# RWKV front of a two-layer trunk: decay and rate projected side by side, keys ahead of receptance and values, two wide products moved from GpSimd to VectorE

### What is the reference?

```
xx = shift(h) - h
mixed = h + xx * mu                      # six of them: r, k, v, w, a, g
r, k, v = mixed[:3] @ w_rkv              # 1024 x 1024 each
w_log = -softplus(-(w_dec0 + tanh(xw @ w_dec1) @ w_dec2)) - 0.5      # rank 64
decay = exp(-exp(w_log))
a = sigmoid(a0 + (xa @ a1) @ a2)                                     # rank 64
g = sigmoid(xg @ g1) @ g2                                            # rank 128
kk = normalised(k * k_k)                 # each head of 64 to length 1
k = k * (1 + (a - 1) * k_a)
o = rwkv7_scan(r, decay, k, v, kk, a)    # per token: S = S*w + (S@-kk)(kk*a) + v k;  o = S r
```

### What was edited?

The low-rank step. Decay and rate go in side by side: their first matmuls alternate, decay into partitions 0 to 63 of a bank and rate into 64 to 127, and so do the second ones, which read rows 0 to 63 and 64 to 127 and write two banks (`decay_and_rate`). For that the rate's second weight is loaded to partitions 64 to 127. The gate's first matmuls (`gate_first`) stand between them, its second ones (`gate_second`) move behind the keys and their lengths. VectorE's mixes now run w, a, k, g, r, v.

The order of projections. Keys are projected without interruption, then come the four lengths, the gate's second matmuls and the four key products, and only then receptance and values.

The products. VectorE takes the two 128x2048 products from GpSimd, and runs them behind the two transposes that end the inversion. GpSimd's clearing of `X` now signals by itself, and the transpose into `X` waits for that.

```diff
@@ SP: where the second low-rank weights land @@
-                    srcs = [(wt[0:64, 0:D], t["od_w_dec2"][0]), (wt[0:64, D:2 * D], t["od_a2"][0]),
-                            (wt[:, 2 * D:3 * D], t["od_g2"][0])]
+                    srcs = [(wt[0:64, 0:D], t["od_w_dec2"][0]), (wt[64:P, 0:D], t["od_a2"][0]),
+                            (wt[:, D:2 * D], t["od_g2"][0])]
...
                 elif kind == "la":
-                    sp.wait_ge(lora_full, 3)
+                    sp.wait_ge(lora_full, 2)
                 elif kind == "lb":
-                    sp.wait_ge(proj_full, FULL_LORA)
+                    sp.wait_ge(proj_full, FULL_LORA + 4)
...
@@ GpSimd @@
-            pool.memset(buf(11), 0.0)
-            pool.wait_ge(rw_exp, 4)
-            pool.wait_ge(proj_evac, 26 + 12 + 8)
-            pool.tensor_tensor(AR[:, :, :, 1, :], by_tile(5), by_tile(10), ALU.mult).then_inc(r_ready, 1)
+            pool.memset(buf(11), 0.0).then_inc(kc_ready, 1)
             pool.wait_ge(keys_ready, 2)
             for pr in range(KB):
-                if pr == 1:
-                    pool.wait_ge(r_ready, 1)
-                    pool.tensor_tensor(by_tile(10), AR[:, :, :, 1, :], rwK, ALU.mult).then_inc(r_ready, 1)
...
@@ TensorE @@
+                for k in range(KB):
+                    for i in range(2):
+                        pe.wait_ge(mix_ready, 5 if i else max(4, k // 2 + 1))
+                        mm = pe.matmul(bank[4][low[i], 0:S], first[i][:, k, :], mixed[i][:, k, :],
+                                       start=(k == 0), stop=(k == KB - 1))
+                mm.then_inc(lora_full, 1)
+
+                def decay_and_rate(u):
+                    two_banks = (proj_bank(), proj_bank())
+                    for c in range(2):
+                        d = 2 * u + c
+                        for i in range(2):
+                            mm = pe.matmul(two_banks[i][:, c * S:(c + 1) * S], second[i][:, d * P:(d + 1) * P],
+                                           lora[0][low[i], :], start=True, stop=True)
...
+                pe.wait_ge(lora_evac, 1)
+                decay_and_rate(0)
+                decay_and_rate(1)
+                gate_first()
+                decay_and_rate(2)
+                decay_and_rate(3)
...
-                pe.wait_ge(mix_ready, 7)
+                pe.wait_ge(mix_ready, 6)
                 rkv(0, 0)
-                rkv(0, 1, early_lengths)
-                pe.wait_ge(mix_ready, 8)
-                rkv(1, 0, late_lengths)
+                rkv(0, 1)
+                pe.wait_ge(lora_evac, 2)
+                early_lengths()
+                late_lengths()
+                gate_second()
                 pe.wait_ge(kk_max, 4)
                 for j in range(4):
                     key_products(j)
+                pe.wait_ge(mix_ready, 8)
+                rkv(1, 0)
                 rkv(1, 1)
...
@@ ScalarE, the order of the evacuations @@
-                evac_products(0)
-                evac_products(1)
-                evac_T(rT, 0)
-                evac_products(2)
-                evac_products(3)
+                for u in range(4):
+                    evac_keys(u)
+                for u in range(4):
+                    key_root(u)
+                evac_T(ggT, 0)
+                evac_T(ggT, 4)
+                for j in range(4):
+                    evac_products(j)
...
@@ VectorE @@
-                    i = (3, 4, 5, 1, 0, 2)[n]
+                    i, place = ((3, 0), (4, 1), (1, 0), (5, 1), (0, 1), (2, 0))[n]
...
-                dve.wait_ge(proj_evac, 26 + 4)
+                dve.wait_ge(proj_evac, FULL_IN + 7)
...
+                dve.wait_ge(kc_ready, 1)
+                dve.transpose(X[:, :, 0:32].rearrange("p u c -> p c u"), inner).then_inc(inverted, 1)
+                dve.wait_ge(rw_exp, 4)
+                dve.wait_ge(proj_evac, FULL_LORA + 8)
+                tt_(AR[:, :, :, 1, :], by_tile(5), by_tile(10), ALU.mult).then_inc(r_ready, 1)
                 dve.wait_ge(r_ready, 1)
-                dve.transpose(X[:, :, 0:32].rearrange("p u c -> p c u"), inner).then_inc(inverted, 1)
+                tt_(by_tile(10), AR[:, :, :, 1, :], rwK, ALU.mult).then_inc(r_ready, 1)
```

More of the change, by code:

```diff
@@ L133, in trunk @@
     FULL_LORA = FULL_IN + 12
+    FULL_RANKS = FULL_IN + 8
     USED = [4, 6]
@@ L1198, in _, with gate_first, gate_second @@
                          wa[:, 1024:2048].rearrange("p (k n) -> p k n", k=KB)]
-                second = [wl[0:64, 0:D], wl[0:64, D:2 * D], wl[:, 2 * D:3 * D]]
-                rank = [64, 64, P]
-                for i in range(3):
+                second = [wl[0:64, 0:D], wl[64:P, 0:D], wl[:, D:2 * D]]
+                low = [slice(0, 64), slice(64, P)]
+                for k in range(KB):
[11 more added lines that the diff above has]
+                                           lora[0][low[i], :], start=True, stop=True)
+                            if c:
+                                mm.then_inc(proj_full, 1)
+                def gate_first():
+                    pe.wait_ge(mix_ready, 7)
                     for k in range(KB):
-                        pe.wait_ge(mix_ready, i + 4 if i else k // 2 + 1)
-                        mm = pe.matmul(bank[4][0:rank[i], 0:S], first[i][:, k, :], mixed[i % 2][:, k, :],
+                        mm = pe.matmul(bank[5][:, 0:S], first[2][:, k, :], mixed[1][:, k, :],
                                        start=(k == 0), stop=(k == KB - 1))
                     mm.then_inc(lora_full, 1)
-                    pe.wait_ge(lora_evac, i + 1)
+                def gate_second():
                     for u in range(4):
@@ L1211, in _ @@
                             d = 2 * u + c
-                            mm = pe.matmul(ps[:, c * S:(c + 1) * S], second[i][:, d * P:(d + 1) * P],
-                                           lora[i][0:rank[i], :], start=True, stop=True)
+                            mm = pe.matmul(ps[:, c * S:(c + 1) * S], second[2][:, d * P:(d + 1) * P], lora[1],
+                                           start=True, stop=True)
                         mm.then_inc(proj_full, 1)
+                pe.wait_ge(lora_evac, 1)
[4 more added lines that the diff above has]
+                decay_and_rate(3)
                 def head_sums(ps, src):
@@ L2329, in mix @@
                             link(ts_(xx[:, b:b + 2, 0:1], hT[:, b:b + 2, 0:1], -1.0, None, ALU.mult))
-                        ins = stt(mixed[n % 2][:, b, :], xx[:, b, :], col("od_mu", i * KB + b), hT[:, b, :],
+                        ins = stt(mixed[place][:, b, :], xx[:, b, :], col("od_mu", i * KB + b), hT[:, b, :],
                                   ALU.mult, ALU.add)
@@ L2359, in _ @@
                 tt_(kmid[:], cum[:, :, MID], cum[:, :, P + MID], ALU.subtract).then_inc(rw_diff, 1)
-                dve.wait_ge(lora_full, 3)
-                mix(4)
-                dve.wait_ge(proj_evac, 26 + 8)
+                dve.wait_ge(proj_evac, FULL_IN + 8)
                 for b in range(KB):
@@ L2370, in _ @@
                 tt_(buf(8), buf(8), buf(5), ALU.mult).then_inc(keys_ready, 1)
+                dve.wait_ge(lora_full, 2)
+                mix(4)
                 def key_max(u):
```

52 lines of the change are left out of this document (21 added, 31 removed).

### What did one profiled run look like?

One profiled execution on the slowest core, in us unless ns is written; L12 is line 12 of the kernel. 1 busy time (PEld: TensorE's weight loads), 2 busy tenths in 40 slices (PEclk: granted clock), 3 DMA queues, 4 the chain that ended last, 5 costly groups with the idle time before them and its releaser, 6 DMA issues.

```text
span 1218.6 us, 15728 instructions
## 1 busy us (share of the span) xinstructions
PE 1147.1 (94%) x6533; PEld 751.5 (62%) x6533; DVE 431.5 (35%) x946; ACT 269.7 (22%) x444; POOL 93.4 (8%) x107
## 2 busy tenths in 40 slices
PE   4799999998989999999999699989999999999996
PEld 2686698984478844444455378838878744444553
DVE  0364754265720511111111484884432511111113
ACT  2222110414220411111111353323330411111113
POOL 5002221200000100000000001341000100000000
PEclk9999899999989899999999799998999899999999
DMA  9787765339966389959999521000069589999990
GB/s 351 267 325 276 276 230 184 139 103 380 402 244 251 138 289 387 387 185 387 387 387 341 215 94 44 1 0 2 2 232 389 207 324 387 387 387 387 387 363 35
DMA packets 157180, 309.56 MB, mean 254 GB/s; under 512 B 9568, under 2 KB 10940, under 8 KB 157116
## 3 DMA queue, kind: packets, MB, share of 16 engines
q1 hardware_dynamic: 156320, 307.39, 69.4%
q10 hardware_dynamic: 796, 1.23, 0.3%
HBM read 307.55 MB, written 1.05 MB: 253 GB/s over the span
## 4 chain that ended last, share of the span: by engine, by line
PE 85%; DVE 6%; SPq 3%; ACT 2%; DMA 1%; issue 1%; ACTq 1%; DVEq 0%
PE bank L1147 19%; PE bank L792 15%; PE bank L1171 10%; PE bank L853 7%; PE bank L1079 6%; PE bank L1071 6%; PE bank L803 2%; PE bank L916 2%; DVE scratch L2420 2%; PE bank L825 1%; PE bank L1204 1%; DVE arena L1976 1%; PE bank L1212 1%; PE bank L1383 1%; DVE scratch L2422 1%
## 5 line engine op out<-in xcount | busy, mean ns | idle before, releaser
L792 PE MATMUL bank<-arena,ring 128*128 128x256 f32 x960 | 211.5, 382 | 5.7 <-DMA ring<-in_ev_w_in 3.0
L792 PEld LDWEIGHTS bank<-arena,ring 128*128 128x128 f32 x960 | 182.7, 191 | 31.0 <-DMA ring<-in_ev_w_in 3.4
L1147 PE MATMUL bank<-ring,arena 128*64 128x512 f32 x704 | 153.7, 592 | 0.0
L1147 PEld LDWEIGHTS bank<-ring,arena 128*64 128x64 f32 x704 | 50.4, 137 | 99.6 <-issue 99.4
L2293 DVE TENSOR_TENSOR arena<-arena,bank 128x512 f32<-128x512 f32 x17 | 11.7, 688 | 220.7 <-PE bank L1147 220.7
L853 PE MATMUL bank<-arena,ring 128*128 128x256 f32 x384 | 85.0, 385 | 2.9 <-issue 2.9
L1079 PE MATMUL bank<-arena 128*128 128x256 f32 x336 | 84.6, 400 | 1.7 <-issue 1.7
L1147 PE MATMUL bank<-arena 128*64 128x512 f32 x384 | 84.1, 592 | 0.0
L853 PEld LDWEIGHTS bank<-arena,ring 128*128 128x128 f32 x384 | 74.1, 193 | 13.6 <-issue 3.2
L1071 PEld LDWEIGHTS bank<-arena 128*128 128x128 f32 x608 | 69.3, 192 | 13.8 <-issue 13.8
L1071 PE MATMUL bank<-arena 128*128 128x128 f32 x608 | 72.7, 278 | 0.0
(11 more groups left out here) (362 smaller groups left out, 1322.1 us busy)
## 6 DMA issues: line engine op xcount, KB each, us to landing
ring<-in_moe_w SPq DMA_DIRECT2D x112, 1024.0 KB, 14.2
arena<-in_moe_w SPq DMA_DIRECT2D x80, 1024.0 KB, 14.2
ring<-in_mod_w SPq DMA_DIRECT2D x24, 2048.0 KB, 11.2
ring<-in_ev_w_in SPq DMA_DIRECT2D x13, 2048.0 KB, 13.0
ring<-in_od_w_rkv SPq DMA_DIRECT2D x6, 2048.0 KB, 13.6
ring<-in_ev_w_out SPq DMA_DIRECT2D x4, 2048.0 KB, 17.3
ring<-in_od_w_o SPq DMA_DIRECT2D x2, 2048.0 KB, 10.3
arena<-in_x ACTq DMA_DIRECT2D x1, 1024.0 KB, 9.4
```

Source lines behind the costliest of these rows:

```text
L792: mm = pe.matmul(ps[:, c * S:(c + 1) * S], w_cols(slot)[:, k, (2 * half + c) * P:(2 * half + c + 1) * P], src[:, k, :], start=(k == 0), st ...
L1147: mm = pe.matmul(bank[4 + half][e * C:(e + 1) * C, :], hgT[:, kb, e * C:(e + 1) * C], piece(slots[e], kb), start=(kb == 0), stop=(kb == KB ...
```

### How fast was the old version?

| what | value |
|---|---|
| median of 3 runs | 1223.91 us (1222.65 to 1224.27) |
| the profiled execution's own time | 1220.31 us |
| its span, first to last instruction | 1218.6 us |
| TensorE busy | 94% of the span |
| granted TensorE clock, mean | 0.969 |
| front of RWKV, first mix to first solve matmul | 697.6 to 823.3 us of the span |

### Did it help?

Run time stayed within half a per cent, up by 0.45%.

The changed kernel takes 1229.64 us (median of 18 runs, 1225.39 to 1234.78) against 1224.33 us (18 runs, 1217.72 to 1229.44): ratio 1.0045, 95% interval 1.0027 to 1.0062, or 3.3 to 7.6 us slower. Its profiled execution took 1231.96 us (span 1230.2).

A forecast was written before the change was run, and what follows sets the result against it. TensorE, busy 94%, was taken to bound the kernel, except that the inversion decides at the front's end. Terms 2.5 + 2.2 + 1.6 + 0.9 - 2.8 = 4.4 us slower, on 1223.91 gives 1228.3 us; range 1223.0 to 1233.0.

The forecast's parts named there:

- second low-rank matmul starts: Decay and rate's paired matmuls: all but the first wait for the end of the second mix, at 707.2.
- pair at lower clock costs: First decay and rate matmuls, starting from idle: 1.6 to 3.3 us more at 1.2 GHz, 2.2 taken.
- gate's first matmuls at lower clock cost: Gate and start of keys, after the wait for k and g: 0 to 3.4 us, 1.6 taken.
- keys start: Start of key projection after the low-rank step: 723.0 against 725.64 before, a gain of 2.6 us.
- idle ahead of the key products: Between the gate's second step and the first key product: TensorE idles for 5.0 us.
- the clock's share there: Waits at the key products: lower clock costs 0 to 3.0 us, 0.9 taken.
- first round shorter by: Solve's start, now behind dense work at full clock: at most 4.1 us back, 2.8 taken.
- The products: Inversion's end: moving them frees 8.4 us of stall; alone 6.6 at most, here only the old idle time.
- The waits: TensorE's waits for mixes before the pair and the gate, and for the key chain before the key products (5.0 us).
- rival that the chain is covered: Before the key products: TensorE never waits at the fourth maximum, kernel gets faster, near 1221 us; chance 0.07.
- The clock: After the new waits: forecast that it drops; rival that it holds, 1224.4 us, no change, chance 0.19.
- three restarts: Pair, gate and key products after idle: 2.2, 1.6 and 0.9 us taken; paid in full 3.3, 3.4 and 3.0.

The follow-up runs named there:

- e5: Changed kernel plus matmuls that nobody reads, put into three of TensorE's waits; 1219.50 us, ratio to before 0.9968.
- e2: Changed kernel with the projections back in the old order, pair and products kept as changed; 1220.71 us, ratio to before 0.9975.
- second executions: Kernel before and changed kernel, both unchanged, each profiled once more; one run each, 1225.03 and 1230.64 us.
- e1: Kernel before with only the two wide products moved from GpSimd to VectorE; 1212.22 us, ratio to before 0.9901.
- e4: Changed kernel with the two wide products back on GpSimd; 1229.44 us, ratio to before 1.0043.

### Why was the prediction right, and where it was not?

The forecast was 4.4 us slower, 1228.3 us; measured were 5.3 us and 1229.64. Step by step, in us (starts counted from the first mix):

| step | predicted | measured | shown by |
|---|---|---|---|
| second low-rank matmul starts | 9.6 | 9.7 | profile after |
| pair at lower clock costs | 2.2 | 2.4 | e5 |
| gate's first matmuls at lower clock cost | 1.6 | 3.0 | e5 |
| keys start | 29.2 | 31.1 | profile after |
| idle ahead of the key products | 5.0 | 5.0 | profile after, e2 |
| first key product to receptance, at full clock | 7.0 | 7.0 | e5 |
| the clock's share there | 0.9 | 1.6 | e5 |
| receptance to solve | 56.1 | 56.1 | profile after |
| first round shorter by | 2.8 | 2.7 or 5.8 | second executions |

- **The products** were read rightly: alone they take the solve to the end of the values (e1), and behind the new order they buy nothing (e4). I had put "6.6 us at most" on them alone; with the first round's return, which I counted under the clock, it is 11.6 by the medians.
- **The waits** were right to a few tenths, since every piece of the chain ahead of the key products had its row. At full clock (e5) keys start 25.7 us after the first mix, and 723.0 - 697.6 = 25.4 was predicted. No step of the inversion takes more than 0.41 us now, and its last transpose ends 18.8 us ahead of the values. The rival that the chain is covered has fallen: TensorE waited 4.99 us.
- **The halves overlap**: 30 records in 3.67 us (e5), the time that one of the two alone took for its 16. That rival has fallen too.
- **The clock** did not hold, so that rival has fallen as well, and it is where the terms were mis-sized. I took 1.6 for the gate, near the price of one row at 0.58, and it was the full 3.0; the key products were 1.6 and not 0.9. The front came out 135.6 against 125.7 + 2.5 + 2.2 + 1.6 + 0.9 = 132.9, 2.7 longer, keys 0.7 us behind the 728 that I had named as the last (31.1 after the first mix is 728.7 on before's scale), and the solve 9.9 us after before's, counted from the first mix, where I had said 4 to 9.
- What made up for it is the solve's return, which I bounded by 4.1 us from one execution; the second shows 5.8. So the sum was right with two errors of opposite sign in it, and that they nearly cancel is luck. The gate's term and the solve's were each the price of a stretch at half clock read from one row, and the 0.9 at the key products had no row of its own. My middle values for the three restarts sum to 4.7 us and full payment at every restart to 9.7; measured were 7.0, about halfway: the pair (2.4) and the key products (1.6) came nearer to the middle values, the gate (3.0 of 3.4) nearer to full payment.

The Trainium skill, "TensorE: Matmul & The Clock Gate", Part 1, says that the slow stretch at a kernel's start differs in length between runs of the same kernel; here a round in mid-kernel does so too, with 13.3 and 16.4 us. It also puts the cost of such ramps at below 1% of a typical kernel's span; the three restarts that e5 takes away, 7.0 us of 1230 or 0.6%, agree, and yet they exceed the whole effect of the change.

The two profiled executions differ by 11.65 us, over twice the medians' difference. 7.2 of it is front and first round; the other 4.5 lie in stages that are the same in both kernels, as the start of the span (first mix at 697.62 and 700.28). Taken alone, the two executions would have shown the change at over twice its cost.

### What carries over to other kernels?

A change with several parts has no single sign: here one part is worth 1% alone and nothing measurable beside the others, since they move the end that decides away from it. Price each part in the order in which it will run. Work that runs side by side on TensorE needs its inputs at the same time, so ask first who feeds it, and put there what needs only one of them. Count a new wait of TensorE as idle, and ask of the matmuls behind it whether they will run slow as well: 3.66 and 4.99 us here had that price, 2.87 us in e5 had not. A few matmuls that nobody reads show in one run which of the two it is.

### What did the runs show of the hardware?

- The stretch at half clock after the same idle differs between executions of the same kernel: the solve's first round took 13.3 us after 6.66 us of idle and 16.4 after 6.60.
- Not every idle of a length costs it: 2.87 us in e5, behind dense work but for 0.70 us, left the clock at 1.00, while 3.66 us in the changed kernel, with only 2.0 us of matmuls between it and a wait of 0.86, was followed by 6.67 us at about half clock (0.55). The 2.85 us before's stretch at 0.58 stand behind thin work as well, 1.10 us of matmuls at 912.35 after a wait of 1.54; I had read them as the price of the 2.85 alone.
- Matmuls on the two column halves, in turn and at full clock, take the time that one half's take alone (3.67 us for 30 records against 3.67 for 16).
